# Last normalisation's offsets as one split product of 66 rows, and changed orders at the stage boundaries of a one-core decoder layer

**Profile.** One profiled execution on the slowest core, in us unless ns is written; L12 is line 12 of the kernel. 1 busy time (PEld: TensorE's weight loads), 2 busy tenths in 40 slices (PEclk: granted clock), 3 DMA queues, 4 the chain that ended last, 5 costly groups with the idle time before them and its releaser, 6 DMA issues.

```text
span 2293.4 us, 40998 instructions
## 1 busy us (share of the span) xinstructions
PE 2162.7 (94%) x15396; PEld 1951.4 (85%) x15396; DVE 1194.5 (52%) x1762; ACT 724.1 (32%) x916; POOL 323.8 (14%) x608
## 2 busy tenths in 40 slices
PE   5889999999999889989999899999999999999988
PEld 2358888889999766669999699999999999999985
DVE  4743333323374355566644666645665466446666
ACT  1022222222132344442322544323332333233332
POOL 0035454300033311100000000000100010001100
PEclk9779999999899999989999999999999999999997
DMA  8989889996556799947798545456544654465442
GB/s 286 303 280 317 270 268 286 299 323 168 154 151 172 274 342 349 315 141 224 209 273 233 161 137 152 124 144 174 150 137 127 176 146 133 121 184 149 119 140 82
DMA packets 579573, 469.70 MB, mean 205 GB/s; under 512 B 17139, under 2 KB 503507, under 8 KB 578755
## 3 DMA queue, kind: packets, MB, share of 16 engines
q1 hardware_dynamic: 569115, 439.56, 63.3%
q0 software_dynamic: 7088, 21.23, 2.7%
q10 hardware_dynamic: 3264, 7.44, 1.0%
HBM read 441.71 MB, written 26.47 MB: 204 GB/s over the span
## 4 chain that ended last, share of the span: by engine, by line
PE 59%; DVE 3%; ACT 1%; issue 1%; DMA 1%; SPq 1%; DVEq 0%; POOL 0%; ACTq 0%; POOLq 0%
PE bank L1039 17%; PE bank L1040 17%; PE bank L1041 17%; PE bank L1229 1%; PE bank L1177 1%; PE bank L1163 1%; PE bank L1413 1%; PE bank L980 1%; PE bank L1348 0%; PE bank L1324 0%; ACT wH L1442 0%; PE bank L1215 0%; DMA kpage<-in_cache_k 0%; DMA late_w<-in_w_ada 0%; SPq L575 0%
## 5 line engine op out<-in xcount | busy, mean ns | idle before, releaser
L1039 PE MATMUL bank<-hH,wH 128*128 128x320 f32 x2432 | 762.5, 314 | 3.5 <-DVE wL L1755 2.5
L1040 PE MATMUL bank<-hL,wH 128*128 128x320 f32 x2432 | 755.5, 311 | 0.0
L1041 PE MATMUL bank<-hH,wL 128*128 128x320 f32 x2432 | 755.1, 310 | 0.0
L1750 DVE TENSOR_TENSOR wL<-ring,wH 128x2048 fp32r<-128x2048 f32 (+3 forms) x200 | 381.6, 1908 | 262.7 <-ACT wH L1442 262.7
L1039 PEld LDWEIGHTS bank<-hH,wH 128*128 128x128 f32 x2432 | 460.6, 189 | 40.1 <-issue 35.4
L1040 PEld LDWEIGHTS bank<-hL,wH 128*128 128x128 f32 x2432 | 460.6, 189 | 0.0
L1041 PEld LDWEIGHTS bank<-hH,wL 128*128 128x128 f32 x2432 | 460.3, 189 | 0.0
L1442 ACT ACTIVATE wH<-ring 128x2048 fp32r<-128x2048 f32 (+3 forms) x200 | 321.6, 1608 | 389.3 <-PE bank L1041 389.3
L1755 DVE TENSOR_TENSOR wL<-pring,wH 128x2048 fp32r<-128x2048 f32 x64 | 175.8, 2750 | 352.4 <-ACT wH L1447 352.1
L1039 PE MATMUL bank<-fH,wH 128*128 128x320 f32 x704 | 219.0, 311 | 11.2 <-DVE fL L2301 11.2
L1040 PE MATMUL bank<-fL,wH 128*128 128x320 f32 x704 | 218.2, 310 | 0.0
(11 more groups left out here) (431 smaller groups left out, 2719.0 us busy)
## 6 DMA issues: line engine op xcount, KB each, us to landing
ring<-in_w_up SPq DMA_DIRECT2D x88, 1024.0 KB, 5.8
ring<-in_w_ada SPq DMA_DIRECT2D x80, 1024.0 KB, 10.5
pring<-in_w_in SPq DMA_DIRECT2D x64, 1024.0 KB, 8.2
kpage<-in_cache_k SPq DMA_DIRECT2D x64, 512.0 KB, 5.6
vpage<-in_cache_v SPq DMA_DIRECT2D x64, 512.0 KB, 5.5
ring<-in_w_down SPq DMA_DIRECT2D x32, 768.0 KB, 4.9
ring<-in_w_down SPq DMA_DIRECT2D x32, 640.0 KB, 4.5
ring<-in_w_out SPq DMA_DIRECT2D x16, 1024.0 KB, 7.8
```

The lines of the kernel that those rows point to most:

```text
L1039: t.matmul(acc, a[:, k, :], high[:, k, :], start=(k == 0), stop=False)
L1040: t.matmul(acc, a[:, k, :], low[:, k, :], start=False, stop=False)
L1041: last = t.matmul(acc, b[:, k, :], high[:, k, :], start=False, stop=(k == K - 1))
L1750: v.tensor_tensor(wL[cc % 2][:, 0:K, :], ring[cc][:, 0:K, :], wH[cc % 2][:, 0:K, :].bitcast(F32), SUB)\
```

**Old kernel.**

| What | Value |
|---|---|
| Median time, three runs | 2294.14 us |
| Profiled execution's own time | 2295.34 us |
| Its span | 2293.4 us |
| TensorE matmul busy | 2162.7 us, 94% |
| VectorE busy | 1194.5 us, 52% |
| ScalarE busy | 724.1 us, 32% |
| TensorE in the last 29.4 us | 19.52 us busy, mean granted clock 0.59 |
| TensorE from 2200 to 2264 us (last down stage) | 61.21 of 64.00 us busy |
| One 128x320 matmul of the stream starts after the one before | about 0.147 us |
| Mean high-part copy (ACT) and low-part subtraction (DVE) of a 16-tile weight | 1.91 and 2.29 us |

**Reference program.**

```python
h = x * (1 + sc1) + sh1
q, k, v, u, ga, gb = split(h @ w_in)
att = stick_breaking(q, k_all, v_all)               # with a paged cache for the samples
y_s = s5(u); y_s = gelu(y_s); y_s = y_s * sigmoid(y_s @ w_glu + b_glu)
merged = sigmoid(ga) * (att @ w_att_br) + sigmoid(gb) * (y_s @ w_ssm_br)
x = layernorm(ALPHA * x + (1 + g1) * (merged @ w_out), ln1_g, ln1_b)
h2 = x * (1 + sc2) + sh2
up = h2 @ w_up                                      # 2048 -> 2 * 5632
conv = conv_b + sum(conv_w[i] * ext[:, i:i + t] for i in range(3))
val, gate = split(conv)
f = (gelu(gate) * val) @ w_down                     # 5632 -> 2048
x = layernorm(ALPHA * x + (1 + g2) * f, ln2_g, ln2_b)
```

**Modification.** The nine offset products read 66 rows in fp32r instead of two rows in f32: rows 0, 32 and 64 pair the high and low parts of both factors, the rest is zero, and four banks are used in turn instead of three. At each stage hand-over the first two products of a stage share turns: a down stage does product 0 without its last two tiles k, then the first part of product 1, then the rest of both; the first up stage goes by fours of k. In the up stage VectorE does the convolution of product n ahead of the subtraction for product n + 2. The merge stage's wait for the GLU result moves from ahead of the first product to ahead of the second. Of the five row transposes in the last down stage, the fifth comes one product later. The last modulation weights are loaded three positions earlier in the queue, and the small tiles of the last normalisation get new addresses.

```diff
-    gb_rows = at("gb_rows", [2, 3 * BLOCK], r_h + 3 * D * 4 + NC * 2 * P * 4)
+    gb_rows = at("gb_rows", [66, 3 * BLOCK], r_h + 3 * D * 4 + NC * 2 * P * 4)
+    gb_parts = at("gb_parts", [66, 3 * BLOCK], r_f + 6 * EB + CH, F32R)
-    offset_rows = at("offset_rows", [2, 3 * P], r_small2)
+    offset_rows = at("offset_rows", [66, 3 * P], r_small2, F32R)
+    offset_cols = at("offset_cols", [P, 3, 66], r_small2 + 1536)
...
-    offset_banks = (0, 1, 3)
+    offset_banks = (0, 1, 3, 2)
... sync
-                    if n == 4:
+                    if n == 1:
                         for k in range(11, 14):
                             load_late(k)
-                    if n == 5:
+                    if n == 2:
                         for k in range(14, LATE_UNITS):
                             load_late(k)
... gpsimd
+            own.step(g.memset(gb_rows[:], 0.0))
+            for row in (0, 32, 64):
+                pool.dma_start(gb_rows[row:row + 1, :], ln2_g[:, 0:3 * BLOCK]).then_inc(S["wide_landed"], 16)
+                pool.dma_start(gb_rows[row + 1:row + 2, :], ln2_b[:, 0:3 * BLOCK]).then_inc(S["wide_landed"], 16)
... tensor
+            def first_two(n0, K, high, low, ready, parts):
+                for cc, first, end in parts:
+                    product(n0 + cc, cc, K, nth_pair(n0), high, low, ready, first=first, end=end if end < K else None)
+            def around_last(K):
+                return (0, 0, K - 2), (1, 0, K // 2 - 1), (0, K - 2, K), (1, K // 2 - 1, K)
+            by_fours = (0, 0, 4), (1, 0, 4), (0, 4, 8), (1, 4, 8), (0, 8, 16), (1, 8, 16)
...
-            pe.wait_ge(S["s_ready"], KA)
...
+            def merge_pass(i, _):
+                for cc in range(4):
+                    if cc == 1:
+                        pe.wait_ge(S["s_ready"], KA)
+                    products(i, MERGE, cc, KA, *operands[cc % 2])
...
-                for cc in range(4):
-                    products(0, n0, cc, K, high, low, ready if cc == 0 else None)
+                first_two(n0, K, high, low, ready, parts)
+                for cc in range(2, 4):
+                    products(0, n0, cc, K, high, low)
...
                         if n == ROWS_AT:
-                            rows_turns()
+                            pe.wait_ge(S["own_pool"], rows_copied[0])
+                            turn(list(rows_out_turns())[:4])
+                        if n == ROWS_AT + 1:
+                            turn(list(rows_out_turns())[4:])
...
             for n in range(9):
                 tt, rows = tokens[n % 3]
-                if n >= 3:
-                    pe.wait_ge(S["centred"], KD + n - 2)
-                t.matmul(bank[offset_banks[n % 3]][0:rows, :], offset_rows[:, tt * P:tt * P + rows], gb_rows[:, n // 3 * BLOCK:n // 3 * BLOCK + BLOCK],
+                if n >= 4:
+                    pe.wait_ge(S["centred"], KD + n - 3)
+                t.matmul(bank[offset_banks[n % 4]][0:rows, :], offset_rows[:, tt * P:tt * P + rows], gb_parts[:, n // 3 * BLOCK:n // 3 * BLOCK + BLOCK],
... scalar, last down stage
+                    if n == GROUPS_AT[0] - 2:
+                        act.wait_ge(S["wide_landed"], 128)
+                        a.activation(gb_parts[:], gb_rows[:], ACT.Copy).then_inc(S["squared"], 1)
... vector, up stage
-                        split_ahead(i, n0, cc, next_ks, ks_of["up0"])
...
                         v.scalar_tensor_tensor(out=dst[:, 0:EXT - 2], in0=e[:, 2:EXT], scalar=cw[:, ds(ch + 4 * JF, 1)],
                                                in1=dst[:, 0:EXT - 2], op0=MUL, op1=ADD).then_inc(S["ext_read"], 1)
+                        split_ahead(i, n0, cc, next_ks, ks_of["up0"])
... vector, last down stage and last normalisation
+                    if n == GROUPS_AT[0] - 1:
+                        dve.wait_ge(S["squared"], KD + 1)
+                        own.step(v.tensor_tensor(gb_parts[32:34, :], gb_rows[32:34, :], gb_parts[32:34, :].bitcast(F32), SUB))
...
+            own.step(v.tensor_copy(offset_cols[:, :, 0:33:32].bitcast(F32R), offset3[:].unsqueeze(2).to_broadcast([P, 3, 2])))
+            v.tensor_tensor(offset_cols[:, :, 64], offset3[:], offset_cols[:, :, 0], SUB).then_inc(S["rstd_ready"], 1)
```

More of the change, by code:

```diff
@@ L258, in hybrid_step @@
     rows_t = at("rows_t", [2 * JF, NC * 2, P], r_h + 3 * D * 4)
-    gb_rows = at("gb_rows", [2, 3 * BLOCK], r_h + 3 * D * 4 + NC * 2 * P * 4)
+    gb_rows = at("gb_rows", [66, 3 * BLOCK], r_h + 3 * D * 4 + NC * 2 * P * 4)
+    gb_parts = at("gb_parts", [66, 3 * BLOCK], r_f + 6 * EB + CH, F32R)
     g_wide = at("g_wide", [P, D], r_f)
     b_last = at("b_last", [P, BLOCK], small + 13312)
[L262 to L265, removed]
-    offset_rows = at("offset_rows", [2, 3 * P], r_small2)
+    offset_rows = at("offset_rows", [66, 3 * P], r_small2, F32R)
+    offset_cols = at("offset_cols", [P, 3, 66], r_small2 + 1536)
+    stats = at("stats", [P, 3, 5, 6], r_small2 + 2336)
+    moments = at("moments", [P, 3, 2], r_small2 + 2720)
+    var3, sd3, rstd3, newton3, offset3 = (at(n, [P, 3], r_small2 + 2752 + 32 * i) for i, n in enumerate(("var3", "sd3", "rstd3", "newton3", "offset3")))
     bank = [nc.alloc_psum_tensor(f"bank{i}", [P, 512], F32) for i in range(8)]
@@ L912, in _ @@
             pool.dma_start(b_last[:], ln2_b[:, 3 * BLOCK:].to_broadcast([P, BLOCK])).then_inc(S["wide_landed"], 16)
-            pool.dma_start(gb_rows[0:1, :], ln2_g[:, 0:3 * BLOCK]).then_inc(S["wide_landed"], 16)
-            pool.dma_start(gb_rows[1:2, :], ln2_b[:, 0:3 * BLOCK]).then_inc(S["wide_landed"], 16)
+            own.step(g.memset(gb_rows[:], 0.0))
+            for row in (0, 32, 64):
+                pool.dma_start(gb_rows[row:row + 1, :], ln2_g[:, 0:3 * BLOCK]).then_inc(S["wide_landed"], 16)
+                pool.dma_start(gb_rows[row + 1:row + 2, :], ln2_b[:, 0:3 * BLOCK]).then_inc(S["wide_landed"], 16)
             own.mark(g.memset(stats[:], 1.0))
             own.mark(g.memset(moments[:], 1.0))
-            own.step(g.memset(offset_cols[:], 1.0))
+            own.step(g.memset(offset_cols[:], 0.0))
+            own.step(g.memset(offset_cols[:, :, 1:34:32], 1.0))
             wide_set.append(own.count)
@@ L1036, in product @@
                 for k in range(first, end or K):
-                    if ready and k % ready[2] == 0:
+                    if ready and (k % ready[2] == 0 or k == first):
                         pe.wait_ge(ready[0], ready[1] + k // ready[2] + 1)
@@ L1316, in _ @@
             pe.wait_ge(S["att_s"], SB + 1)
-            pe.wait_ge(S["s_ready"], KA)
             operands = [(attH, attL), (sH, sL)]
-            passes(pe, "merge", None, 0, lambda i, _: [products(i, MERGE, cc, KA, *operands[cc % 2]) for cc in range(4)])
+            def merge_pass(i, _):
[3 more added lines that the diff above has]
+                    products(i, MERGE, cc, KA, *operands[cc % 2])
+            passes(pe, "merge", None, 0, merge_pass)
             def mean_of_four(nth, four):
@@ L1339, in conv_turns @@
                 turn(conv_state_turns())
-            def rows_turns():
-                pe.wait_ge(S["own_pool"], rows_copied[0])
-                turn(rows_out_turns())
             def variance(nth):
@@ L1361, in _, with dense @@
             late_turn(2)
-            def dense(n0, n, K, high, low, ready, behind=None):
-                for cc in range(4):
-                    products(0, n0, cc, K, high, low, ready if cc == 0 else None)
+            def dense(n0, n, K, high, low, ready, parts, behind=None):
+                first_two(n0, K, high, low, ready, parts)
+                for cc in range(2, 4):
+                    products(0, n0, cc, K, high, low)
                 if behind:
@@ L1374, in _ @@
                 if q == 0:
-                    dense(first_of["up0"], nj // 2, KD, hH, hL, (S["h2_ready"], 0, FOUR), lambda: late_turn(3))
+                    dense(first_of["up0"], nj // 2, KD, hH, hL, (S["h2_ready"], 0, FOUR), by_fours, lambda: late_turn(3))
                 else:
@@ L1380, in _ @@
                 if q < len(QUARTERS) - 1:
-                    dense(first_of[f"down{q}"], KD // 4, nj, fH, fL, (S["f_ready"], down + 1, 1))
+                    dense(first_of[f"down{q}"], KD // 4, nj, fH, fL, (S["f_ready"], down + 1, 1), around_last(nj))
                 else:
-                    for n in range(KD):
-                        products(n // 4, first_of[f"down{q}"], n % 4, nj, fH, fL, (S["f_ready"], down + 1, 1) if n == 0 else None)
+                    first_two(first_of[f"down{q}"], nj, fH, fL, (S["f_ready"], down + 1, 1), around_last(nj))
+                    for n in range(1, KD):
+                        if n > 1:
+                            products(n // 4, first_of[f"down{q}"], n % 4, nj, fH, fL)
                         if n == ROWS_AT:
-                            rows_turns()
+                            pe.wait_ge(S["own_pool"], rows_copied[0])
+                            turn(list(rows_out_turns())[:4])
+                        if n == ROWS_AT + 1:
```

(30 more changed lines are left out.)

**Effect.** Change in run time: -0.9%.

The changed kernel takes 2276.05 us (median of five runs, 2272.67 to 2278.53); the kernel before, run beside it, 2293.01 us (median of five, 2289.76 to 2297.84). The ratio is 0.991 with a 95% interval of 0.9886 to 0.9934. The profiled execution took 2272.67 us, its span is 2271.0 us.

What follows compares the result with a forecast made beforehand. TensorE, 94% busy, was taken to bound the kernel, leaving only its waits between stages and the tail to win. The terms -7.5 - 2.3 - 2.7 - 6.2 + 0.5 gave -18 us: 2276 us, range 2269 to 2283.

Steps and rivals of the forecast that it cites:

- The down hand-overs: Four up-to-down hand-overs: the 11.2 us wait for fL goes, about 1 us each is given back, net -7.5 us.
- The tail: Offset products at the end: VectorE's nine steps run back to back in about 6.8 us, net -6.2 us.
- The closer stores: At the end of the tail: stores closer together return some 0.8 us of the 7 us won.
- Merge: Start of merge: its first product of 8 tiles covers the 3.0 us sL wait, -2.3 us.
- The row transposes: Last down stage: the 2.9 us wait for the fifth row transpose goes, -2.7 us.
- added steps: Last down stage: the added copy and subtraction cost perhaps 0.5 us.
- By fours in the first up stage: First two products of the first up stage: sharing turns by fours brings about 0.
- The late weights: Late modulation weights, a 5.6 us wait: issued only when their slot comes free, so the earlier queue place brings nothing.
- The way to slower: Up stages: later low parts could cost 88 products 0.3 us each, adding 26 us, about 2302 us; slower had chance 0.02.

**Why the prediction was right, and where its terms were off.**

**The outcome.** The kernel became 0.9% faster, 2276.05 us where 2276 had been forecast. The main cause lies at the four hand-overs from an up stage to a down stage, where TensorE waited for the low part (fL) of the last f tile: VectorE now makes it earlier, and TensorE has tiles of the next product to do meanwhile. With both of these parts undone the four down stages took 10.47 us more. The second cause is the tail, which the nine offset products no longer pace: with two f32 rows put back the stage from the first of them to the end took 21.39 us instead of 13.48. The hand-over to merge and the last down stage's row transposes gave 2.7 us each, by the traces; no run put either back by itself. The agreement to the microsecond is partly luck: by stage the change is worth 21.2 us from the GLU product on, where the sum had 18, terms that were off by 3.0, 1.7 and 2.5 us partly cancel, and the part of the program ahead of the GLU product varied by 8 us from trace to trace.

**The down hand-overs, forecast -7.5 us, measured -10.5.** The forecast took the four waits for fL, 11.2 us by the profile's list of waits, as gone, and gave back about 1 us each, because the tiles left of product 1 are a little short for splitting the next weights. The mechanism was right, and the give-back nearly so; what was put too small is what the waits had cost. Count by the starts of the matmuls: 960 of them make the unaltered up stage of 140.80 us, 0.1467 us each, so a down stage of 12 tiles, 576 matmuls, needs 84.48 us and one of 10 tiles, 480 matmuls, 70.40 us. The first three down stages took 2.87, 2.87 and 4.99 us more than that before the change and 0.56, 0.56 and 1.28 us after it; of a 10-tile stage's excess 0.23 us lies at its end, in both kernels. At the hand-overs alone the four waits had cost 2.88, 2.88, 4.76 and 3.27 us, 13.8 us together, and what TensorE now waits for low parts of weights costs 0.56, 0.56, 1.07 and 1.12 us, 3.3 us together where 3.7 had been given back. In the list these new waits show as 0.29 us, and as 0.28 and 0.25 to 0.31 us (ahead of products 1 and 2) in a 10-tile stage: the profile counts idle time from the end of a matmul, 0.31 us behind its start, where the next one usually starts after 0.147 us, and behind a wait the second matmul starts only 0.25 us after the first. So the list shows each wait some 0.27 us below its cost.

The wait at the third hand-over cost another 1.4 to 1.5 us, which the sum had not looked for. Windows of the kernel before around it (stretch, its length, busy time and instructions of TensorE's matmuls, its weight loads, VectorE, ScalarE and GpSimd, TensorE's granted clock, DMA share and rate):

```profile
1965.20:1969.20 4.00, 4.00 (x29) 3.85 (x27) 2.02 (x3) 1.66 (x3) 0.57 (x3) 1.00 0.10 30
1969.20:1972.30 3.10, 0.12 (x1) 0.00 (x0) 2.36 (x6) 0.48 (x1) 0.00 (x0) 0.99 0.60 182
1972.30:1975.50 3.20, 3.17 (x12) 3.18 (x13) 1.16 (x2) 1.27 (x1) 0.00 (x0) 0.50 0.10 28
1975.50:1980.00 4.50, 4.50 (x32) 4.50 (x31) 1.31 (x2) 1.05 (x1) 0.00 (x0) 0.99 0.45 132
```

TensorE waited 3.0 us for fL and came back at clock 0.50, the 1.2 GHz level: its next 12 matmuls took 0.267 us each in place of 0.147, some 1.4 us (12 x 0.12). Without the wait that is gone too; hence -3.71 us in that stage (4.99 - 1.28).

**The two parts overlap.** The two parts are the reorder on VectorE, with the convolution ahead of the weight split, and the shared turns of the first two products. Undoing the shared turns alone cost 1.36 us in the four stages, undoing the reorder alone 3.37 us, both 10.47 us. So the reorder by itself brings 9.1 us (10.47 - 1.36), the shared turns by themselves 7.1 us (10.47 - 3.37), and the second one added only closes what the first has left.

**The tail, forecast -6.2 us, measured -7.9.** The forecast let VectorE's nine steps, which had waited for the f32 products, run back to back. Right in its mechanism. The step was taken at 0.75 us, as it stood between waits; back to back it took 0.67 us, 6.00 us for nine where 6.8 had been forecast. The closer stores were to return 0.8 us; from VectorE's last step to the end it was 3.75 us before (2293.4 - 2289.65) and 3.94 after (2271.0 - 2267.06), so they returned 0.2. Of the tail's two novelties, the split into fp32r rows and the fourth bank, only the split counts: with the split kept and three banks the nine steps still took 6.00 us, and with four banks and the f32 rows back the stage took the 21.39 us of before. The Trainium skill, FP8 and Floating Point Precision, TensorE Precision Notes, says that a true FP32 matmul is four passes through the array. The traces agree roughly: at the same granted clock of 0.50 nine f32 products kept TensorE busy for 16.87 us, 1.87 us each, and four fp32r products of 66 rows took 2.08 us, 0.52 each, a ratio of 3.6.

**Merge, forecast -2.3 us, measured -2.7** (3.02 us won ahead of merge, 0.33 lost in it). The forecast let the first product, which doesn't read the GLU's last result, cover the 3.0 us wait for it (sL), and gave back 0.7 us because product 1's weights are split behind that result. The wait is gone, but the give-back lay elsewhere and the size is luck: product 1 started without a wait, and two things that the sum didn't have nearly cancel. Before, TensorE came back from the wait at a low clock, as the window shows (columns as above), and the first product took 4.91 us where a later one takes 3.52:

```profile
1034.07:1037.30 3.23, 3.23 (x13) 3.23 (x14) 0.69 (x1) 0.00 (x0) 0.00 (x0) 0.55 0.85 361
```

After, the fifth product waits 1.14 us for its low part, because ScalarE sat idle until the weight had landed (timeline of ScalarE and TensorE; in the other traces with this order the wait was 0.89 to 1.37 us):

```profile
1043.07 1.06 ACT L1463 ACTIVATE wH<-ring 128x1024 fp32r<-128x1024 f32 x1 [4.63 <-DMA ring<-in_w_att_br]
...
1045.52 0.41 PE L1043 MATMUL bank<-attH,wH 128*128 128x320 f32 x1 [1.14 <-DVE wL L1774]
```

**The row transposes, forecast -2.7 us, and 0.5 us for added steps, measured -2.7 in all.** With both hand-over parts undone the last down stage still took 86.44 us instead of 89.18. The fifth transpose no longer waits: the transposes took 5.02 us of TensorE's time before, with a wait of 2.94 us, and 1.80 after. The copy and the subtraction of gamma's and beta's rows, for which the 0.5 us stood, took 1.48 us of ScalarE and 1.75 us of VectorE, and TensorE waited for neither. Two other added steps cost about 0.4 us: VectorE splits the offset itself just ahead of TensorE's last transposes, before and after:

```profile
2270.65 0.78 PE L1405 MATMUL bank<-ident,offset_cols 128*2 128x128 f32 x3 [3.82 <-DVE offset_cols L2363]
```

```profile
2256.11 0.88 PE L1427 MATMUL bank<-ident,offset_cols 128*66 128x128 f32 x3 [4.22 <-DVE offset_cols L2392]
```

**By fours in the first up stage, forecast 0, measured +2.5 us.** The forecast put the turns by fours of the first up stage's first two products at about 0. This step failed: it took for granted that they cost nothing where they win nothing. They win nearly nothing, as with whole products TensorE waits 0.2 us for hL. They cost 2.8 us of waiting for product 2's low part: the two products share their tiles until 8 are left of product 1, 3.5 us, and behind the end of product 0 come a table load of 1.28 us, the eviction, a high part of 1.92 us and a low part of 2.28 us. With whole products there the stage took 172.43 us instead of 174.57, so the turns themselves cost some 2.1 to 2.5 us. The Trainium skill, ScalarE: Activation LUTs, What ACT_TABLE_LOAD costs, gives about 1283 ns for the load itself; the trace agrees with 1.28 us.

**The late weights, forecast nothing, measured nothing.** The forecast was that they are issued only when a slot comes free, so an earlier place in the queue brings nothing. The last but one of them was issued 147.6 us after the out stage's start before (1296.7 - 1149.1) and 147.5 us after the change (1292.7 - 1145.2). The stages from out to the late modulation took 159.50 and 159.66 us, within their scatter, and TensorE's wait for these weights was 5.6 and 5.0 us.

**The way to slower.** Had the later low part in the middle of the up stages come too late, each of 88 products would have paid. It did not: in the second up stage the low part ended 4.9 us into the running product of 7.04 us before and 5.1 to 5.2 us into it after (4.9 had been forecast), and the later up stages kept their lengths within 0.01 us, with either order. VectorE's idle time ahead of the low part fell from 262.7 to 78.5 us, filled by convolution, while TensorE saw nothing of it.

**What to carry to other kernels.**

At a stage boundary, work that ends a wait goes ahead of work that only prepares a later product; in the middle of the stage the order cost nothing here. Sharing the first two products' tiles hides a late operand, but it shortens the cover for the next weight, so keep enough tiles of the second product behind the end of the first for that weight's whole chain, table loads included, and don't share where no operand is late. An engine that is fed by short f32 products can be held up by them (1.87 us a product against a step of 0.67 us here): split the operands into fp32r parts before adding buffers. Price a wait by the distance between the starts of the matmuls around it and by the clock behind it, not by its idle time alone: four waits listed at 11.2 us had cost 13.8.

**What the runs showed of the hardware.**

Waits of the same 3.0 us ended differently. In the kernel before, TensorE waited 3.01 us ahead of merge and 3.01 us at the third and at the fourth hand-over from an up to a down stage. After the first two of these three its next 12 matmuls or so ran at a granted clock of 0.50, for some 3.2 us; after the last one it stayed at 1.00, and so it did after a wait of 2.94 us for the row transposes and after two of 2.6 us. With both hand-over parts undone the third and the fourth hand-over showed the same difference again. With either part alone their waits were 1.2 us, and the clock stayed at 1.00 after both. A wait of TensorE can thus cost nearly half its length again, at some places and not at others. Why they differ is left open; no run took it apart.
